# Masked value copies on ScalarE tile by tile, with new orders in the own rows' stage, the tail and at conditioning piece 3

## The chip, the cores and the metric

One Trainium2 chip, 8 NeuronCores, one launch; all cores run the same program on different data. A core has five engines that run side by side: TensorE (PE; PEld is its weight load), VectorE (DVE), ScalarE (ACT), GpSimd (POOL) and SyncE (SP), which issues the DMAs here. They wait for each other by counting semaphores; each engine takes its own instructions in order. The metric is the device time in microseconds of the slowest core.

## The reference

One layer of a streaming encoder for 2048 prompt rows and 32 sample rows of width 1024:

```
m = silu(c) @ w_ada + b_ada          -> shift1, scale1, gate1, shift2, scale2, gate2
h = LN0(x) * (1 + scale1) + shift1
[u | q | k | v] = h @ w_in           (512 channels each; 8 heads of 64)
a = trailing means of u (windows 2, 4, 8, 16) minus u, a linear map per group, a scale
s = stick-breaking attention of (q, k, v), strictly causal
x = LN1(alpha * x + gate1 * ([a | s] @ w_o))
h = LN0(x) * (1 + scale2) + shift2
x = LN2(alpha * x + gate2 * ((silu(h @ w_g) * (h @ w_u)) @ w_down))
```

Outputs are x, the new keys and values, and the last rows of u. In stick-breaking attention a weight is `beta[t,s]` times the product of `1 - beta[t,j]` over the keys between s and t, so each row of scores needs a running product.

## The kernel before

Every core projects keys and values for 2048 rows (the fourth block of 512 is the last prompt block on cores 0 to 3, the second once more on cores 4 to 7), and everything else for 260 rows of its own: two tiles of 128 prompt rows, one near the end of the prompt and one near its start, and 4 sample rows. Weights and activations of the large products are split into a high and a low fp16 half, three products for one.

Order is written out by hand. The list `ORDER` holds steps such as ("p", n, 0), projection job n; ("n", i, 0), normalise x tile i (on DVE, with two small steps on POOL for the root); ("t", b, k), turn chunk k of block b (PE transposes, ACT or DVE scales it). Every engine walks the same list and does its part of each step, so an engine that waits holds up all that stands behind in its list.

**Start.** The conditioning product comes in pieces of 256 columns (`ada_piece`, L1761), each from a DMA of 1 MB (`load_wada`). Pieces 0 to 3 end in the scale that the first block of x needs.

**Own rows' stage.** Jobs are numbered in `JOBS`: 0 to 3 keys and 4 to 7 values of block 1, 8 to 11 sample keys (L1840, 32 columns), 12 sample values (L1844), 13 to 16 queries (L1808), 17 to 20 u (L1811). A job writes one of four PSUM banks, so `project` waits until job p - 4 has been copied out (`wait_out`): values by DVE (L1203), keys, queries and u by ACT. Beside that, ACT scales the eight turned chunks of the own rows (L761, L763), forms the high halves of the own rows (`own_high` "ohi", L868), of the sample rows (`sample_high` "hs", L876) and of the q and u weights (`own_weights_high` "whi", L862), and their squared sums (L848); DVE forms the low halves (`own_low` L1312, `sample_low` L1317, `own_weights_low` "wlo" L1307), the weights' scales (`own_scale` "wsc", L1132 to L1301) and normalises the four tiles of the next block (`norm_x`, L1100 to L1112; "late"). Then PE turns that block (L1789).

**Change to attention.** After the last value job PE weighs the sample rows (L1968) and makes the first scores (`scores`, L2061). DVE makes two masked copies of the last four value tiles (L1417, L1419), which PE first reads at the fifth round of scores; it then copies PE's sample result (L1421), spreads a gate (L1428) and fills MIX (L1433), for which the second scores wait (`so_set`). SP stores the values after the second copy.

**Tail.** The down projection (L2296) runs in `DOWNS` order; the last job but two and one cover the sample rows and tile 1 (columns `REST`), the last two tile 0. ACT gates a job (L1033), PE turns it back (L2123), DVE adds it to x (`pair_residual`, L1687) and takes the statistics (L1691, L1694), POOL forms the root (L720, L721), DVE applies it with LN2's gain and bias and SP stores (L642). Tile 1 goes through ACT for the normalisation (L1083), for which POOL takes two further steps (L725, L726), and DVE follows with gain and bias (L1697, L1698). Tile 0 is last (L1724, L1728).

Of the kernel before, what the change touches and what calls it, by code (L numbers as in the profile page):

```python
# [16 lines left out]
ALU = mybir.AluOpType  # L17
# [6 lines left out]
KD = D // P  # L24
# [42 lines left out]
def encoder_step(nc, x_all, x_own, cache_k, cache_v, hist, cond, w_ada, b_ada, w_in, w_pool, pool_scale,  # L67
# [3 lines left out]
    with ctx:  # L71
# [208 lines left out]
        y_xhat = sem("y_xhat")  # L280
# [95 lines left out]
        ORDER += [("p", V0, 0), ("wsq", 1, 0), ("wsq", 1, 1), ("n", late[1], 0), ("n", late[2], 0), ("e", V0, 0), ("p", Q0, 0)]  # L376
        ORDER += [("wsc", 1, 0), ("whi", 1, 0), ("wlo", 1, 0), ("whi", 1, 1), ("wlo", 1, 1), ("n", late[3], 0)]
        ORDER += [("p", n, 0) for n in range(Q0 + 1, U0)]
# [107 lines left out]
        def _(sp):  # L486
# [17 lines left out]
            def load_wada(i):  # L504
                sp.dma_start(WADA[i].rearrange("p k n -> p (k n)"), w_ada[ADA_AT[i]]).then_inc(wada_in[i], 16)
# [14 lines left out]
            def store_v(b):  # L520
                c, n = (BLK * (b - 1), BLK) if b else (SEQ, TS)
                wait_out(sp, JOBS_TO[b] - 1)
                if b:
                    if b == NB:
                        sp.wait_ge(vb_set, 1)
# [121 lines left out]
        def _(pool):  # L647
# [69 lines left out]
            for i, t in enumerate(ENDS):  # L717
# [3 lines left out]
                ins = pool.tensor_tensor(st[0:n, 27:28], st[0:n, 26:27], small[0:n, 1:2], ALU.pow)  # L721
                if t == 1:

                    own.step(ins)
                    own.step(pool.tensor_tensor(st[0:n, 28:29], st[0:n, 24:25], st[0:n, 27:28], ALU.mult))  # L725
                    ins = pool.tensor_tensor(st[0:n, 29:30], st[0:n, 28:29], small[0:n, 14:15], ALU.mult)  # L726
                ins.then_inc(y_rstd, 1)

        @block.scalar
        def _(act):  # L730
# [344 lines left out]
            for i, (n, cols) in enumerate(DOWNS):  # L1075
# [15 lines left out]
        def _(v):  # L1091
# [217 lines left out]
            def own_low(g):  # L1309

                v.wait_ge(smp_hi, 1 + 2 * g)
# [1082 lines left out]
```

## Time and profile before

| what | us |
|---|---|
| median of 3 runs (lowest, highest) | 613.74 (613.51, 644.63) |
| the profiled execution's own time | 613.39 |
| its span on the slowest core, 6 (all cores 606.5 to 611.7) | 611.7 |
| busy on that core: PE, PEld, DVE, ACT, POOL | 559.1, 369.6, 390.1, 313.5, 127.0 |
| PE's share of the chain that ended last; DVE's; ACT's | 47%, 12%, 7% |

The span runs from the first to the last instruction of a core; the time also holds what lies around it, 1.7 us. A row of a timeline names start, length, engine, line, operation, output and inputs, shape and count, and in brackets how long the engine had been idle and what released it. Where one row holds several instructions their number stands behind the x.

### The profile page before, as it was taken

The page shows a single profiled execution, that of the slowest core. Times are in us where ns is not written, and L with a number is a line of the kernel's source. Part 1 is how long each engine was busy: PE and PEld are TensorE (multiplying, and loading weights), DVE is VectorE, ACT ScalarE, POOL GpSimd, SP SyncE. Part 2 cuts the span into 40 slices and gives each one's busy share as a digit, 9 for nine tenths or more (in the row PEclk, how much of TensorE's full clock was granted, in tenths as well). Part 3 has the DMA queues.
Part 4 walks back from the last instruction along what each step waited for, and adds up shares of the span by engine and source line. Part 5 has one row for each costly group of instructions (what it writes and reads, how often), then busy time and mean ns, then how long its engine had stood idle before and what let it go on. Part 6 is the DMA issues. An engine that isn't in the chain of part 4 may idle for free.

```text
span 611.7 us, 11752 instructions; the slowest of 8 cores (606.5 to 611.7 us)
## 1 busy us (share of the span) xinstructions
PE 559.1 (91%) x4913; PEld 369.6 (60%) x4913; DVE 390.1 (64%) x706; ACT 313.5 (51%) x415; POOL 127.0 (21%) x178
## 2 busy tenths in 40 slices
PE   0789989799999999999889999998999999999993
PEld 0444446564454445444457565558888888988893
DVE  4275565623674334316698887886977689767666
ACT  0184575541231113131377694356889898287841
POOL 2000100000100000400176755111433142610002
PEclk9999999999999999999999999999999999999997
DMA  7998612347565858412540520419667542525201
GB/s 236 323 336 273 218 28 77 100 139 233 192 200 213 268 213 248 139 51 88 190 155 2 208 70 1 133 45 329 213 244 260 179 167 70 194 93 190 96 2 71
DMA packets 21117, 99.24 MB, mean 162 GB/s; under 512 B 3072, under 2 KB 4160, under 8 KB 13512
## 3 DMA queue, kind: packets, MB, share of 16 engines
q1 hardware_dynamic: 21064, 98.48, 47.9%
q8 instruction: 39, 0.64, 0.5%
q14 instruction: 14, 0.11, 0.1%
HBM read 88.27 MB, written 10.21 MB: 161 GB/s over the span
## 4 chain that ended last, share of the span: by engine, by line
PE 47%; DVE 12%; ACT 7%; DMA 4%; issue 4%; POOL 2%; DVEq 0%; POOLq 0%; ACTq 0%
PE ps L1842 9%; PE ps L1840 7%; PE ps L2296 7%; PE ps L2260 6%; DVE work L1466 3%; PE ps L2087 3%; ACT work L958 3%; PE ps L2171 3%; DMA work<-w_ada 2%; PE ps L1761 2%; PE ps L2074 2%; PE ps L2061 2%; DVE work L1478 2%; DMA work<-w_gu 2%; PE ps L1789 1%
## 5 line engine op out<-in xcount | busy, mean ns | idle before, releaser
L2260 PE MATMUL ps<-work 128*128 128x260 f16 (+2 forms) x1296 | 120.0, 253 | 3.1 <-DVE work L1486 2.4
L2260 PEld LDWEIGHTS ps<-work 128*128 128x128 f16 x1296 | 105.2, 97 | 16.0 <-DVE work L1486 3.4
L1842 PE MATMUL ps<-work 128*128 128x512 f16 x384 | 87.6, 384 | 0.2 <-ACT work L802 0.2
L1840 PE MATMUL ps<-work 128*128 128x512 f16 x384 | 86.1, 379 | 1.7 <-DVE work L1266 1.6
L1842 PEld LDWEIGHTS ps<-work 128*128 128x128 f16 x384 | 37.5, 99 | 43.7 <-issue 1.9
L1840 PEld LDWEIGHTS ps<-work 128*128 128x128 f16 x384 | 36.5, 98 | 44.9 <-DVE work L1283 2.4
L2296 PE MATMUL ps<-work 128*128 128x132 f16 (+2 forms) x792 | 62.1, 238 | 1.0 <-DVE work L1642 0.5
L2296 PEld LDWEIGHTS ps<-work 128*128 128x128 f16 x792 | 55.7, 97 | 5.9 <-DVE work L1642 1.0
L1466 DVE SCALAR_TENSOR_TENSOR work<-work,scl 128x2048 f16<-128x2048 f32 x22 | 54.8, 2491 | 5.5 <-ACT work L958 5.4
L662 POOL TENSOR_TENSOR stat<-stat,small 128x1 f32<-128x1 f32 (+2 forms) x25 | 4.8, 191 | 227.3 <-DVE stat L1104 227.3
L948 ACT ACTIVATE work<-work 128x2048 f16<-128x2048 f32 x22 | 41.9, 1904 | 14.5 <-DMA work<-w_gu 14.5
L958 ACT ACTIVATE work<-work,scl 128x2048 f16<-128x2048 f32 x22 | 43.9, 1994 | 2.9 <-DVE inv L1460 2.9
L1761 PE MATMUL ps<-work,cond_t 128*32 128x256 f32 x384 | 28.5, 426 | 17.1 <-DMA work<-w_ada 16.4
L700 POOL TENSOR_TENSOR work<-work 128x1024 f32<-128x1024 f32 x20 | 43.6, 2182 | 2.1
L802 ACT ACTIVATE work<-ps,kbias,stat_y 128x512 f32<-128x512 f32 x16 | 12.1, 778 | 61.9 <-PE ps L1840 61.4
L1445 DVE TENSOR_TENSOR_SCAN work<-ps,carry,work 128x512 f32<-128x512 f32 x32 | 39.3, 1269 | 6.2 <-ACT ps L931 5.8
L929 ACT ACTIVATE work<-ps,z_scl 128x1024 f32<-128x1024 f32 x20 | 22.3, 1115 | 40.6 <-PE ps L2065 31.8
L756 ACT ACTIVATE work<-ps,mod_s 128x512 f16<-128x512 f32 x32 | 20.2, 689 | 42.3 <-PE ps L1789 42.3
L1100 DVE BATCH_NORM_STATS2 stat<-work 128x6 f32<-128x512 f32 (+2 forms) x25 | 17.2, 689 | 29.2 <-DMA work<-x_all 29.0
L1266 DVE SCALAR_TENSOR_TENSOR work<-ps,mod_s,work 128x512 f16<-128x512 f32 x32 | 22.4, 745 | 17.8 <-ACT work L756 17.7
L1478 DVE SCALAR_TENSOR_TENSOR work<-work,scl 128x1408 f16<-128x1408 f32 x16 | 26.9, 1709 | 7.0 <-ACT work L1013 6.9
L1761 PEld LDWEIGHTS ps<-work,cond_t 128*32 128x32 f32 x384 | 11.2, 117 | 32.4 <-issue 20.6
(267 smaller groups left out, 856.9 us busy)
## 6 DMA issues: line engine op xcount, KB each, us to landing
work<-w_ada SPq DMA_DIRECT2D x24, 1024.0 KB, 8.0
work<-w_gu SPq DMA_DIRECT2D x22, 1024.0 KB, 5.7
work<-w_down SPq DMA_DIRECT2D x8, 1408.0 KB, 9.8
work<-x_all SPq DMA_DIRECT2D x16, 512.0 KB, 8.3
work<-w_in SPq DMA_DIRECT2D x2, 2048.0 KB, 23.6
kt_out<-work SPq DMA_DIRECT2D x4, 1024.0 KB, 10.1
v_out<-work SPq DMA_DIRECT2D x4, 1024.0 KB, 11.6
work<-w_o SPq DMA_DIRECT2D x1, 4096.0 KB, 15.6
```

Source lines behind the costliest of these rows:

```text
L700: pool.tensor_tensor(AB[u % 4], AB[u % 4], row[:, :, 1:1 + BLK], ALU.mult).then_inc(prod_set, 1)
L948: act.activation(junk, graw(j), ACT.Square, accum_out=acc[:, SLAB + j:SLAB + j + 1]).then_inc(acc_set, 1)
L958: act.activation(ghl(j)[:, 0].rearrange("p w k n -> p (w k n)"), graw(j), ACT.Identity, scale=scl[:, SLAB + j:SLAB + j + 1]).then_inc(gu_h ...
L1266: v.scalar_tensor_tensor(h[:, k, 1, :], ps[:, turn_bank(blk, k), :], mod_s[:, k, 0:1], h[:, k, 0, :], ALU.mult, ALU.subtract).then_inc(a_l ...
L1445: v.tensor_tensor_scan(stick(u)[:, e, BLK - 1::-1], ps[:, 2 * (u % 2) + e, 511::-1], AB[u % 4][:, e, :], 1.0 if t == FLEX else carry[:, t, ...
L1466: v.scalar_tensor_tensor(lo, graw(j), scl[:, SLAB + j:SLAB + j + 1], hi, ALU.mult, ALU.subtract).then_inc(gu_lo, 1)
L1478: v.scalar_tensor_tensor(lo, WD[n % 3][:, P * j0:P * j1], scl[:, DOWN + n:DOWN + n + 1], hi, ALU.mult, ALU.subtract).then_inc(wd_lo, 1)
L1761: mm = pe.matmul(ps[at:at + TS, 3, 0:256], cond_t[:, k, w0:w0 + TS], w[:, k, :], start=(i == i0 and k < 4), stop=(i == i1 - 1 and k >= 4))
L1840: mm = pe.matmul(ps[:, bank, 0:BLK if b else TS], WKHL[:, wh, i, k, :], h[:, k, xh, :], **se)
L1842: mm = pe.matmul(ps[:, bank, :], h[:, k, xh, cols], WVHL[:, wh, k, :], **se)
L2260: mm = pe.matmul(ps[:, 2 * (u % 3) + w, cols], ghl(j)[:, wh, w, k, :], H2[:, k, xh, cols], start=(k == 0 and (wh, xh) == (0, 0)), stop=(k ...
L2296: mm = pe.matmul(ps[:, DOWN_BANKS[i % 4], cols], WDHL[n % 3][:, wh, j, :], HHL[:, j, xh, cols], start=(j == 0 and (wh, xh) == TERMS[0]), s ...
```

## The change

- The two masked copies leave DVE. `masked_values(i)` on ACT makes both for one tile as soon as DVE has copied it out; the steps ("va", i, 0) stand behind the last block's jobs. SP and PE wait for four increments of `vb_set` in place of one.
- Own rows' stage: ACT scales chunks 4 to 7 before it forms the high halves of the first q weights and of the first own rows; the sample rows' halves come before both. The normalisation of the third late tile goes behind the scale of the u weights, and the two halves of those weights are parted by a query job's copy. The counts in `own_low`, `sample_low` and `project` follow.
- Tail: tile 1 no longer goes through ACT; DVE applies mean and gain to the sample rows and tile 1 as soon as their statistics are there, then root and bias. Tile 0 takes mean and gain ahead of the root as well. POOL loses L725 and L726.
- Piece 3 of the conditioning weights is loaded in two halves, and PE waits for the second at its fifth chunk.

```diff
@@ ORDER, own rows' stage
-        ORDER += [("t", 0, k) for k in range(4)] + [("p", 6, 0), ("e", 5, 0), ("wsc", 0, 0), ("whi", 0, 0), ("wlo", 0, 0)]
-        ORDER += [("ohi", 0, 0), ("olo", 0, 0)]
-        ORDER += [("t", 0, k) for k in range(4, KD)] + [("p", 7, 0), ("e", 6, 0), ("hs", 0, 0), ("e", 7, 0)]
+        ORDER += [("t", 0, k) for k in range(4)] + [("p", 6, 0), ("e", 5, 0), ("wsc", 0, 0)]
+        ORDER += [("t", 0, k) for k in range(4, KD)] + [("p", 7, 0), ("e", 6, 0), ("hs", 0, 0)]
+        ORDER += [("whi", 0, 0), ("wlo", 0, 0), ("e", 7, 0), ("ohi", 0, 0), ("olo", 0, 0)]
...
@@ load_wada
+                w, n = WADA[i].rearrange("p k n -> p (k n)"), 256 * KD // (2 if i == 3 else 1)
+                sp.dma_start(w[:, 0:n], w_ada[ADA_AT[i]][:, 0:n]).then_inc(wada_in[i], 16)
+                if i == 3:
+                    sp.dma_start(w[:, n:2 * n], w_ada[ADA_AT[i]][:, n:2 * n]).then_inc(ada_rest, 16)
@@ ACT
+            def masked_values(i):
+                v_i = V[:, NT - 4 + i, :]
+                wait_out(act, JOBS_TO[NB] - 4 + i)
+                act.wait_ge(s_mm, 2)
+                act.activation(VA[:, i, :], v_i, ACT.Identity, scale=qpos_t[:, 4:5]).then_inc(va_set, 1)
+                act.wait_ge(va_set, i + 1)
+                act.activation(v_i, v_i, ACT.Identity, scale=qpos_t[:, 5:6]).then_inc(vb_set, 1)
@@ ACT, down projection
-                if i == len(DOWNS) - 1:
-                    act.wait_ge(y_rstd, 2)
-                    act.activation(X1[1], X1[1], ACT.Identity, scale=stat_y[:, 1, 27:28],
-                                   bias=stat_y[:, 1, 29:30]).then_inc(y_xhat, 1)
@@ DVE
-            last_v = V[:, NT - 4:NT, :]
-            v.tensor_scalar(VA, last_v, qpos_t[:, 4:5], None, ALU.mult).then_inc(va_set, 1)
-            v.wait_ge(va_set, 1)
-            v.tensor_scalar(last_v, last_v, qpos_t[:, 5:6], None, ALU.mult).then_inc(vb_set, 1)
...
+            v.wait_ge(y_aggr, 2)
+            for t in ENDS[:2]:
+                own.done(v.scalar_tensor_tensor(x, x, st[0:n, 24:25], LN2[0][0:n, :], ALU.subtract, ALU.mult))
+            for i, t in enumerate(ENDS[:2]):
+                v.wait_ge(dve, own.n - 1 + i)
+                v.wait_ge(y_rstd, i + 1)
+                v.scalar_tensor_tensor(x, x, st[0:n, 27:28], LN2[1][0:n, :], ALU.mult, ALU.add).then_inc(y_done[t], 1)
             pair_residual(PAIRS - 1, ENDS[2:])
-            v.wait_ge(y_rstd, 3)
+            v.wait_ge(y_aggr, 3)
             for cols in halves:
                 own.done(v.scalar_tensor_tensor(x, x, st[:, 24:25], LN2[0][:, cols], ALU.subtract, ALU.mult))
+            v.wait_ge(y_rstd, 3)
...
```

VectorE in the own rows' stage, after the scale of the q weights; before, then now (line numbers of the changed kernel are up to 12 higher; L1203 or L1210 copies value jobs 6 and 7 out):

```order
L1307 SCALAR_TENSOR_TENSOR work<-work,stat_y 128x2048 [waits w_hi]
L1312 SCALAR_TENSOR_TENSOR work<-work,scl 128x4x305 [waits smp_hi]
L1203 SCALAR_TENSOR_TENSOR work<-ps,fac,work 128x512 [waits bias_set,proj_mm]
L1206 SCALAR_TENSOR_TENSOR work<-work,k_scl 128x512 [waits k_hi]
L1317 SCALAR_TENSOR_TENSOR smp_hl<-work,scl,smp_hl 128x8x32 [waits smp_hi]
L1203 SCALAR_TENSOR_TENSOR work<-ps,fac,work 128x512 [waits bias_set,proj_mm]
L1206 SCALAR_TENSOR_TENSOR work<-work,k_scl 128x512 [waits k_hi]
L1312 SCALAR_TENSOR_TENSOR work<-work,scl 128x4x305 [waits smp_hi]
L1307 SCALAR_TENSOR_TENSOR work<-work,stat_y 128x2048 [waits w_hi]
```

```order
L1210 SCALAR_TENSOR_TENSOR work<-ps,fac,work 128x512 [waits bias_set,proj_mm]
L1213 SCALAR_TENSOR_TENSOR work<-work,k_scl 128x512 [waits k_hi]
L1324 SCALAR_TENSOR_TENSOR smp_hl<-work,scl,smp_hl 128x8x32 [waits smp_hi]
L1314 SCALAR_TENSOR_TENSOR work<-work,stat_y 128x2048 [waits w_hi]
L1210 SCALAR_TENSOR_TENSOR work<-ps,fac,work 128x512 [waits bias_set,proj_mm]
L1213 SCALAR_TENSOR_TENSOR work<-work,k_scl 128x512 [waits k_hi]
L1319 SCALAR_TENSOR_TENSOR work<-work,scl 128x4x305 [waits smp_hi] x2
L1314 SCALAR_TENSOR_TENSOR work<-work,stat_y 128x2048 [waits w_hi]
```

The first low half of the q weights (128x2048) moved from the front to between the sample rows' low half and the copy of value job 7, and the first low half of the own rows moved behind that copy.

VectorE a little later, from the second late tile (x_in1; now the fifth row on) to the low halves of the u weights; before, then now:

```order
L1100 BN_STATS stat<-work 128x6 [waits x_in1]
L1103 BN_STATS stat<-work 128x6
L1104 BN_AGGR stat<-stat 128x2 [waits dve_steps]
L1112 TENSOR_SCALAR work<-work,stat 128x1024 [waits a_rstd]
L1209 TENSOR_SCALAR work<-ps,fac 32x512 [waits proj_mm]
L1132 TENSOR_SCALAR small<-ps 128x1 [waits knorm_mm]
L1134 TENSOR_SCALAR stat_y<-small 128x1 [waits dve_steps]
L1136 TENSOR_SCALAR stat_y<-small 128x1
L1301 TENSOR_TENSOR stat_y<-stat_y,inv 128x1 [waits dve_steps]
L1307 SCALAR_TENSOR_TENSOR work<-work,stat_y 128x2048 [waits w_hi] x2
```

```order
L1216 TENSOR_SCALAR work<-ps,fac 32x512 [waits proj_mm]
L1139 TENSOR_SCALAR small<-ps 128x1 [waits knorm_mm]
L1141 TENSOR_SCALAR stat_y<-small 128x1 [waits dve_steps]
L1143 TENSOR_SCALAR stat_y<-small 128x1
L1308 TENSOR_TENSOR stat_y<-stat_y,inv 128x1 [waits dve_steps]
L1107 BN_STATS stat<-work 128x6 [waits x_in1]
L1110 BN_STATS stat<-work 128x6
L1111 BN_AGGR stat<-stat 128x2 [waits dve_steps]
L1119 TENSOR_SCALAR work<-work,stat 128x1024 [waits a_rstd]
L1314 SCALAR_TENSOR_TENSOR work<-work,stat_y 128x2048 [waits w_hi] x2
```

The scale of the u weights now comes ahead of a tile's normalisation, which stands between it and the low halves that wait for ACT's high ones.

VectorE in the tail, from the statistics of the sample rows and tile 1 to the residual of tile 0; before, then now:

```order
L1694 BN_AGGR stat_y<-stat_y 4x2 [waits dve_steps]
L1691 BN_STATS stat_y<-work 128x6 [waits res2_set]
L1694 BN_AGGR stat_y<-stat_y 128x2 [waits dve_steps]
L1714 SCALAR_TENSOR_TENSOR work<-work,stat_y 4x1024 [waits y_rstd]
L1715 SCALAR_TENSOR_TENSOR work<-work,stat_y 4x1024 [waits dve_steps]
L1697 TENSOR_TENSOR work<-work 128x1024 [waits y_xhat]
L1698 TENSOR_TENSOR work<-work 128x1024 [waits dve_steps]
L1687 SCALAR_TENSOR_TENSOR work<-work,ps 128x256 [waits dn_tr]
```

```order
L1696 BN_AGGR stat_y<-stat_y 4x2 [waits dve_steps]
L1693 BN_STATS stat_y<-work 128x6 [waits res2_set]
L1696 BN_AGGR stat_y<-stat_y 128x2 [waits dve_steps]
L1714 SCALAR_TENSOR_TENSOR work<-work,stat_y 4x1024 [waits y_aggr]
L1714 SCALAR_TENSOR_TENSOR work<-work,stat_y 128x1024
L1720 SCALAR_TENSOR_TENSOR work<-work,stat_y 4x1024 [waits y_rstd,dve_steps]
L1720 SCALAR_TENSOR_TENSOR work<-work,stat_y 128x1024 [waits y_rstd,dve_steps]
L1689 SCALAR_TENSOR_TENSOR work<-work,ps 128x256 [waits dn_tr]
```

There are four large instructions before and after; the first of them no longer waits for POOL, and none waits for ACT.

## Rows read from the trace of the kernel before

**Rows 1.** Spans and mean granted clock, two of the cores.

```profile
core 1: 609.9 us, clock 0.994
core 6: 611.7 us, clock 0.992
```

**Rows 2.** Core 6, stretches: length, busy us of each engine, PEclk, DMA share, GB/s.

```profile
88.80:93.10 4.30, 4.30 (x15) 1.64 (x14) 2.50 (x4) 2.79 (x7) 0.00 (x0) 0.60 0.73 231
...
113.50:118.90 5.40, 3.47 (x24) 2.18 (x24) 4.41 (x5) 1.97 (x8) 0.74 (x2) 1.00 0.36 33
```

**Rows 3.** Timeline of core 2, own rows' stage: start, us, engine, line.

```profile
87.08 0.51 PE L1789 MATMUL ps<-ident,work 128*128 128x128 f32 x3 [1.53 <-ACT work L763]
...
88.19 2.75 PE L1842 MATMUL ps<-work 128*128 128x512 f16 x12
...
89.79 0.54 ACT L876 ACTIVATE smp_hl<-work,scl 128x256 f16<-128x256 f32 x1
...
90.63 0.48 DVE L1317 SCALAR_TENSOR_TENSOR smp_hl<-work,scl,smp_hl 128x256 f16<-128x256 f32 x1
91.03 0.74 DVE L1203 SCALAR_TENSOR_TENSOR work<-ps,fac,work 128x512 f32<-128x512 f32 x1
91.25 2.55 PE L1840 MATMUL ps<-smp_hl,work 128*128 128x32 f16 x96 [0.31 <-DVE smp_hl L1317]
...
93.73 5.35 PE L1844 MATMUL ps<-work,smp_hl 128*32 128x512 f16 x24
...
99.53 0.69 DVE L1100 BATCH_NORM_STATS2 stat<-work 128x6 f32<-128x512 f32 x1
...
107.16 3.90 ACT L862 ACTIVATE work<-work,stat_y 128x2048 f16<-128x2048 f32 x2 [4.63 <-DVE stat_y L1301]
109.20 4.62 DVE L1307 SCALAR_TENSOR_TENSOR work<-work,stat_y 128x2048 f16<-128x2048 f32 x2 [2.07 <-ACT work L862]
...
111.70 1.73 PE L1811 MATMUL ps<-work 128*128 128x305 f16 x12 [1.80 <-ACT work L784]
...
113.73 0.69 DVE L1100 BATCH_NORM_STATS2 stat<-work 128x6 f32<-128x512 f32 x1
...
117.05 1.09 PE L1789 MATMUL ps<-ident,work 128*128 128x128 f32 x8 [1.44 <-DVE work L1112]
```

**Rows 4.** Timeline of core 6, the second half of value job 7.

```profile
88.84 4.44 PE L1842 MATMUL ps<-work 128*128 128x512 f16 x12
```

**Rows 5.** Timeline of core 6, change to attention.

```profile
295.27 2.79 PE L1968 MATMUL ps<-work 128*32 128x128 f32 x80
...
296.71 1.28 DVE L1417 TENSOR_SCALAR work<-work,qpos_t 128x2048 f32<-128x2048 f32 x1
...
299.23 0.42 DVE L1421 COPY work<-ps 128x256 f32<-128x256 f32 x1
...
300.92 0.82 PE L2061 MATMUL ps<-work 64*128 64x512 f16 x6 [0.78 <-DVE small L1436]
```

**Rows 6.** Timeline of core 6, tail.

```profile
597.70 1.27 DVE L1714 SCALAR_TENSOR_TENSOR work<-work,stat_y 4x1024 f32<-4x1024 f32 x1 [0.33 <-POOL stat_y L721]
597.90 1.49 POOL L721 TENSOR_TENSOR stat_y<-stat_y,small 128x1 f32<-128x1 f32 x1
...
601.91 1.23 DVE L1697 TENSOR_TENSOR work<-work 128x1024 f32<-128x1024 f32 x1 [1.64 <-ACT work L1083]
602.19 0.33 PE L2123 MATMUL ps<-ident,work 128*128 128x128 f32 x1 [0.49 <-ACT work L1033]
...
604.32 0.41 DVE L1687 SCALAR_TENSOR_TENSOR work<-work,ps 128x256 f32<-128x256 f32 x1
...
605.84 0.55 POOL L721 TENSOR_TENSOR stat_y<-stat_y,small 128x1 f32<-128x1 f32 x1
606.42 1.42 DVE L1724 SCALAR_TENSOR_TENSOR work<-work,stat_y 128x512 f32<-128x512 f32 x2 [0.94 <-POOL stat_y L721]
```

**Rows 7.** Timeline of core 3, conditioning piece 3.

```profile
25.14 1.35 PE L1761 MATMUL ps<-work,cond_t 128*32 128x256 f32 x16 [0.21 <-DMA work<-w_ada]
```

More of the change, by code:

```diff
@@ L371, in encoder_step @@
         ORDER += [("wsq", 0, 0), ("p", 4, 0), ("wsq", 0, 1), ("p", 5, 0), ("e", 4, 0), ("n", late[0], 0)]
-        ORDER += [("t", 0, k) for k in range(4)] + [("p", 6, 0), ("e", 5, 0), ("wsc", 0, 0), ("whi", 0, 0), ("wlo", 0, 0)]
-        ORDER += [("ohi", 0, 0), ("olo", 0, 0)]
-        ORDER += [("t", 0, k) for k in range(4, KD)] + [("p", 7, 0), ("e", 6, 0), ("hs", 0, 0), ("e", 7, 0)]
+        ORDER += [("t", 0, k) for k in range(4)] + [("p", 6, 0), ("e", 5, 0), ("wsc", 0, 0)]
+        ORDER += [("t", 0, k) for k in range(4, KD)] + [("p", 7, 0), ("e", 6, 0), ("hs", 0, 0)]
+        ORDER += [("whi", 0, 0), ("wlo", 0, 0), ("e", 7, 0), ("ohi", 0, 0), ("olo", 0, 0)]
         ORDER += [("p", n, 0) for n in range(JOBS_TO[1], V0)] + [("ohi", 1, 0), ("olo", 1, 0), ("whi", 0, 1), ("wlo", 0, 1)]
-        ORDER += [("p", V0, 0), ("wsq", 1, 0), ("wsq", 1, 1), ("n", late[1], 0), ("n", late[2], 0), ("e", V0, 0), ("p", Q0, 0)]
-        ORDER += [("wsc", 1, 0), ("whi", 1, 0), ("wlo", 1, 0), ("whi", 1, 1), ("wlo", 1, 1), ("n", late[3], 0)]
-        ORDER += [("p", n, 0) for n in range(Q0 + 1, U0)]
+        ORDER += [("p", V0, 0), ("wsq", 1, 0), ("wsq", 1, 1), ("n", late[1], 0), ("e", V0, 0), ("p", Q0, 0)]
+        ORDER += [("wsc", 1, 0), ("n", late[2], 0), ("whi", 1, 0), ("wlo", 1, 0), ("p", Q0 + 1, 0), ("whi", 1, 1)]
+        ORDER += [("wlo", 1, 1), ("n", late[3], 0)]
+        ORDER += [("p", n, 0) for n in range(Q0 + 2, U0)]
         for i in range(4):
@@ L408, in encoder_step @@
                     ORDER.append(("s", i - 1, 0))
+                if b == NB and i > 4:
+                    ORDER.append(("va", i - 5, 0))
+        ORDER.append(("va", 3, 0))
         FLEX, NEAR, FARQ = 2, 1, 0
@@ L524, in store_v @@
                     if b == NB:
-                        sp.wait_ge(vb_set, 1)
+                        sp.wait_ge(vb_set, 4)
                     sp.dma_start(v_out[c:c + n, :].rearrange("(i p) c -> p i c", p=P),
@@ L720, in _ @@
                 own.step(pool.tensor_tensor(st[0:n, 26:27], st[0:n, 25:26], small[0:n, 0:1], ALU.add))
[L721 to L727, printed above, removed]
+                pool.tensor_tensor(st[0:n, 27:28], st[0:n, 26:27], small[0:n, 1:2], ALU.pow).then_inc(y_rstd, 1)
         @block.scalar
@@ L921, in _ @@
                     sample_sigmoids(a - 1)
+                elif what == "va":
+                    masked_values(a)
             def break_stick(u):
@@ L1309, in own_low @@
             def own_low(g):
-                v.wait_ge(smp_hi, 1 + 2 * g)
+                v.wait_ge(smp_hi, 2 + g)
                 v.scalar_tensor_tensor(HOL[g][:, :, 1, 0:NU], H_OWN[:, 4 * g:4 * g + 4, 0:NU], scl[:, HS:HS + 1],
@@ L1315, in sample_low @@
             def sample_low():
-                v.wait_ge(smp_hi, 2)
+                v.wait_ge(smp_hi, 1)
                 v.scalar_tensor_tensor(smp_hl[:, :, 1, :], H_OWN[:, :, C_SMP:NC_OWN], scl[:, HS:HS + 1],
@@ L1414, in _ @@
             v.wait_ge(s_mm, 2)
-            v.wait_ge(vals_out, sum(job[0] == "v" for job in JOBS))
-            last_v = V[:, NT - 4:NT, :]
-            v.tensor_scalar(VA, last_v, qpos_t[:, 4:5], None, ALU.mult).then_inc(va_set, 1)
-            v.wait_ge(va_set, 1)
-            v.tensor_scalar(last_v, last_v, qpos_t[:, 5:6], None, ALU.mult).then_inc(vb_set, 1)
             v.wait_ge(so_mm, 1)
@@ L1759, in ada_piece @@
                 for k in range(KD):
+                    if (i, k) == (3, KD // 2):
+                        pe.wait_ge(ada_rest, 16)
                     at = TS * (k % 4)
@@ L1820, in project @@
                 if b == 0:
-                    pe.wait_ge(smp_lo, 2)
+                    pe.wait_ge(smp_lo, 1)
                 elif p:
@@ L2217, in _ @@
                         pe.wait_ge(gate_set, 1)
-                        pe.wait_ge(vb_set, 1)
+                        pe.wait_ge(vb_set, 4)
                     weigh(m - 4)
```

16 lines of the change are left out of this document (5 added, 11 removed).

## The prediction, as put on record before the run

> **What bounds the kernel now.** I read four views, in this order. The busy shares of the page say that PE is the bound over the span (559.1 of 611.7 us) and that it has the largest part of the chain that ended last, so a change is worth what PE's waits give back, plus what the tail has behind PE's last product. The spans of the cores come second, because the metric is the slowest one: core 6 has 611.7 us, core 1 609.9 [rows 1]. Third, the granted clock by stretches: core 6 fell to a mean of 0.60 of full speed for 4.3 us in the own rows' stage [rows 2], and its 12 matmuls there took 4.44 us [rows 4] where core 2's took 2.75 [rows 3]. So a part of core 6's distance to the others lies in the very stage that is reordered. Last, the timelines of the four places. The same idle times stand on all cores in the own rows' stage, and I work it out on core 2, whose clock did not fall: PE waits 1.53 us for ACT at 87.08, 1.80 at 111.70 and 1.44 for DVE at 117.05 [rows 3]. At the change to attention PE waits 0.78 us for DVE [rows 5]. In the tail DVE waits 1.64 us for ACT and 0.94 for POOL [rows 6], behind PE's last turn.
>
> **Own rows' stage, first half.** ACT no longer forms two high halves before it scales chunks 4 and 5, so the wait of 1.53 us goes, and one of about a quarter of a microsecond behind it. The sample rows' high half moves from 89.79 to about 88.0, DVE's low half from 90.63 to 88.85, the first sample key job from 91.25 to 89.5 [rows 3]. What is late next: the q weights' first high half (half of the 3.90 us for two [rows 3]) now runs on ACT from 88.4 to 90.4, DVE's low half of it (2.3, half of 4.62) from 90.4 to 92.7, and only behind that, in DVE's new order, comes the copy of value job 7 (0.74), done at 93.45. The fourth sample key job writes the bank of job 7. PE reaches it at 89.5 + three quarters of 2.55 = 91.4 and has to wait until 93.5: **a new wait of 2.1 us**. The sample values job then starts at 94.1 against 93.73 before. The first half thus gains nothing on core 2, it loses 0.4: the wait has moved, not gone. DVE is put back alike, since the second own-row half waits on ACT behind the last sample key copy: the late tiles start at 99.9 against 99.53.
>
> **Own rows' stage, second half.** Before, DVE went through two late tiles (each 3.2), the sample values' copy and the u scale, then sat idle 2.07 us until ACT had made the first high half, and made both low halves (4.62) [rows 3]. Now the scale comes one tile earlier, ACT's high half runs beside that tile, and the 2.07 us go. The last late tile starts at 113.73 + 0.4 - 2.07 = 112.05, and PE's turns at 117.05 - 1.7 = 115.35. Is PE there by then? The query jobs end 0.4 later than before, 109.9 + 0.4 = 110.3; the first u job then has its first low half (two tiles, copy and scale 7.6, low half 2.3, from 99.9 on: 109.8), waits little for the second at 112.05 and ends at 113.8. So the DVE chain decides, with about 1.6 us of room on PE. **I take 1.6 us.** Ends: 2.07 if the first half costs nothing; 0.8 if PE comes out of the new wait at the lower clock, loses the 1.69 us that rows 3 and 4 show between them, and delays the first query job, for whose squared sums DVE's scale waits.
>
> **The clock on core 6.** If PE has no idle at 87, the stretch at the lower clock has lost its cause. It costs 4.44 - 2.75 = 1.69 us [rows 3, 4], of which the 0.31 us that PE waits there on a core at full clock was hidden. I take 1.2, with ends of 0 and 1.4. Against a new fall behind the new wait speaks that a wait of 1.80 us at 111.70 [rows 3] leaves the next stretch at 1.00, on core 6 too [rows 2].
>
> **Masked copies.** DVE loses two instructions of 1.28 us [rows 5]. That isn't what the end gains. PE's sample product ends at 295.27 + 2.79 = 298.06, so DVE's copy of it moves from 299.23 to 298.2, 1.0 us up. But PE turns that copy back only behind its first scores, which the change doesn't move, and DVE's fill of MIX, for which the second scores wait, comes behind that turn. So less than PE's whole wait of 0.78 us goes [rows 5]: **I take about half, 0.35 us**, ends 0.2 and 0.78. ACT makes eight copies of 512 columns; by half of 3.90 us for 2048 [rows 3] one is under 1 us. Six lie beside earlier value jobs, where ACT has only short copies. The last two run from 296.1, when DVE has copied the last tile, to at most 298.1; the instruction queued behind them, the first scores' sigmoid, is wanted when these are done, not before 298.06 + 0.82 = 298.9 [rows 5]. If that cover were gone, each microsecond beyond would be one for the chain. SP stores the values some 1.5 us earlier, behind the load of w_o; nothing waits for either there.
>
> **Tail.** PE's last turn is done at 602.19 + 0.33 = 602.52, but DVE takes its result only at 604.32, behind tile 1's gain and bias (two of 1.23) that had waited 1.64 us for ACT [rows 6]. Now DVE starts four instructions of 1.27 when the statistics are there (597.70 less its wait of 0.33) and is through at 602.5: the residual moves up by 1.77 us. From there to the root's use were 2.10 us, with 0.94 idle for POOL; tile 0's mean and gain (1.42 for two) now fill that, and POOL's two steps (about 0.9 with the hand-over) run beside them: up to 0.88 more. So 2.65 us at most. The rows hold one thing against it: POOL's L721 took 0.55 us with DVE idle and 1.49 beside a DVE instruction with two tensor inputs [rows 6]. With 0.94 more, POOL is 0.4 late for tile 0, and up to 0.5 for tile 1 in the block of four. **I take 2.2 us**, ends 1.7 and 2.65. ACT's gate of the last job loses the instruction ahead of it, which ended about when the product did: nothing.
>
> The Trainium skill says in GPSIMD Engine Reference, Key points, that GpSimd shares its SBUF interfaces with VectorE and contends with VectorE instructions that have two SBUF inputs. By that rule the early starts are paid for in part, as the 1.49 us agree; what a complete hold would make of it is the first rival.
>
> **Piece 3.** Only on core 3 did PE wait for it at all, 0.21 us [rows 7]; the second half lands no sooner than the whole did. Gain 0 to 0.2. One more DMA issue on SP puts the key weights' issues back by about half a microsecond, which they spend in a full queue anyway: down to -0.2. I take 0.
>
> **Sum.** On core 6: 1.6 + 1.2 + 0.35 + 2.2 = 5.35 us. The profiled execution took 613.39, so 608.0; it stands 0.35 below the median of the runs shown, 613.74, which makes **608.4**. Core 1 without the clock's part gains 4.15 and ends at 605.7 of span against core 6's 606.35, so the slowest core stays the same. With all ends together it would be 606.6 or 611.2.
>
> **Rivals.**
> 1. *POOL is held by DVE altogether.* POOL's steps then wait for DVE's early instructions to end and cost about 0.9 us behind them, for tile 1 and again for tile 0. The residual would come at 603.4, 0.9 earlier than before, and behind it nothing would be won: 1.3 less than I take, 609.7. For it: 1.49 against 0.55 [rows 6]. Against it: that L721 began and ended while DVE still had work, so it isn't held altogether.
> 2. *The clock falls behind the new wait of 2.1 us on the slowest core, or the time won is lost again in a later wait for conditioning weights.* Core 6 then keeps 1.2 of its 2.8 us: 610.0. For it: 1.53 us were enough on core 6 [rows 2, 4]. Against it: PE's room of 1.6.
> 3. *The new order gains nothing in the own rows' stage and at attention*, since the copy of job 7 comes later than I have it: only the tail is left, 611.5.
> 4. *Slower.* The clock falls at the new wait and stays low through the sample values (5.35) and the query jobs (from 99.1 to 109.9): 16.2 us at half speed. Past PE's 1.6 of room and the 5.35 won, the kernel is slower as soon as more than 7 us are lost; the full 16.2 would give 623. For it: the wait lies where core 6's clock fell before [rows 2]. Against it: that fall lasted 4.3 us and cost 1.69.
>
> **How the numbers follow.** Forecast 0.62, rival 1 0.12, rival 2 0.14, rival 3 0.07, rival 4 0.02; 0.03 is left for more than the sum's upper end. The range takes in nearly all of the sum's ends and rivals 1 and 2: 607.0 to 610.9. It leaves out rivals 3 and 4 and a part of the tails. Two per cent, about what a measurement of this kernel tells from no change, is 12 us: no case reaches it, so faster 0.01, same 0.98, slower 0.01.
>
> **What would show it.** PE's wait for ACT at 87 gone; a wait of about 2 us, ended by DVE's value copy, before the fourth sample key job; ACT's high half of the u weights beside a late tile, and PE's turns 1.6 us earlier on a core with full clock; core 6 at 1.00 near 89; the second scores 0.35 us closer to the sample product; L1689 of tile 0 right behind PE's last turn, with two of DVE's early instructions beside POOL's last two steps. Wrong would be: a clock below 1.00 behind the new wait, ACT's copies still running when the first scores are there, POOL ending after DVE's early instructions by more than 0.5 us, or a slowest core whose loss lies between 120 and 290.

## The result, and the profile after

The changed kernel takes 608.86 us (median of 608.65, 608.78, 608.94 and 609.35) against 613.51 and 613.74 before: a ratio of 0.9923, with a 95% interval of 0.9900 to 0.9947. That is less than 2%, and more than nothing. Cores whose clock was lower throughout an execution, and the times of such executions, are left out of all comparisons here; the other cores are called undisturbed.

| | before | after |
| --- | --- | --- |
| profiled execution, us | 613.39 | 608.65 |
| its span, slowest core | 611.7 (core 6) | 606.9 (core 3) |
| PE busy | 559.1 | 559.1 |

The spans by core of the changed kernel, with the mean granted clock:

```profile
core 0: 606.8 us, clock 0.991
core 1: 602.4 us, clock 0.994
core 2: 602.8 us, clock 0.995
core 3: 606.9 us, clock 0.995
core 4: 605.7 us, clock 0.993
core 5: 603.0 us, clock 0.995
core 6: 602.5 us, clock 0.995
core 7: 606.2 us, clock 0.995
```

Core 6, the slowest before [rows 1], is now among the fastest, and four cores stand some 3 to 4 us behind the other four. To see what the change did apart from that, I cut the timelines into stretches between landmarks on PE. Within one kernel a stretch repeats to 0.06 us on every core, the last one to 0.2, unless the clock falls in it or a transfer is late. These are the stretches that changed (us, the value common to the undisturbed cores; in the own rows' stage, before, to those without a fall of the clock, and after, to those where it fell as on core 2):

| from, to | before | after | gain |
| --- | --- | --- | --- |
| first key matmul, first sample key job | 59.19 | 57.38 | 1.81 |
| to the first sample values matmul | 2.48 | 4.77 | -2.29 |
| to the first query matmul | 5.29 | 6.97 | -1.68 |
| to the first u matmul | 12.67 | 10.71 | 1.96 |
| to the first turn behind it | 5.36 | 3.75 | 1.61 |
| **own rows' stage, sum** | **84.99** | **83.58** | **1.41** |
| first scores, second scores | 2.91 | 2.17 | 0.74 |
| to the first slab of the hidden layer | 108.83 | 109.29 | -0.46 |
| PE's end, end of the program | 9.18 | 6.85 | 2.33 |

Together 4.02 us on such a core. With the length of the clock's fall the own rows' stage differs between the cores after the change: it takes 83.38 us on core 7 and 84.31 on core 0. The spans of the four faster cores fell from 606.5–607.6 to 602.4–603.0, which is about this sum; the rest lies in the first loads, which differ from core to core.

**The own rows' stage** on core 2 of the changed kernel, PE's timeline (start, length, line, idle before and what ended it):

```profile
86.22 2.75 PE L1848 MATMUL ps<-work 128*128 128x512 f16 x12
89.70 1.95 PE L1846 MATMUL ps<-smp_hl,work 128*128 128x32 f16 x72 [0.73 <-DVE smp_hl L1324]
93.77 0.77 PE L1846 MATMUL ps<-smp_hl,work 128*128 128x32 f16 x24 [2.12 <-DVE work L1210]
94.47 7.04 PE L1850 MATMUL ps<-work,smp_hl 128*32 128x512 f16 x24
115.90 1.09 PE L1795 MATMUL ps<-ident,work 128*128 128x128 f32 x8 [0.45 <-DVE work L1119]
```

The wait of 1.53 us for ACT [rows 3] is gone, and in its place stands one of 2.12 us ahead of the fourth sample key job, for DVE's copy of value job 7. Behind it the 24 sample values matmuls take 7.04 us where they took 5.35. The stretches of the same core say why (start:end, length, busy us of each engine, PEclk, DMA share, GB/s):

```profile
89.60:91.60 2.00, 1.90 (x72) 1.88 (x72) 0.90 (x1) 2.00 (x3) 0.00 (x0) 1.00 1.03 422
93.80:98.00 4.20, 4.20 (x34) 1.99 (x35) 3.48 (x4) 3.43 (x4) 0.00 (x0) 0.64 0.00 0
98.00:101.40 3.40, 3.40 (x15) 1.32 (x13) 3.40 (x3) 3.31 (x3) 0.00 (x0) 0.94 0.02 5
```

PE's granted clock fell to a mean of 0.64 in the second stretch, between the two levels of 1.2 and 2.4 GHz. It did so behind this wait on all 8 cores. VectorE's idle times in the stage, same core:

```profile
90.70 2.35 DVE L1314 SCALAR_TENSOR_TENSOR work<-work,stat_y 128x2048 f16<-128x2048 f32 x1 [1.14 <-ACT work L863]
96.10 1.49 DVE L1319 SCALAR_TENSOR_TENSOR work<-work,scl 128x1220 f16<-128x1220 f32 x1 [0.33 <-ACT work L869]
97.98 2.35 DVE L1314 SCALAR_TENSOR_TENSOR work<-work,stat_y 128x2048 f16<-128x2048 f32 x1 [0.39 <-ACT work L863]
102.71 0.81 DVE L1119 TENSOR_SCALAR work<-work,stat 128x1024 f32<-128x1024 f32 x1 [0.93 <-POOL stat L670]
104.35 0.16 DVE L1139 TENSOR_SCALAR small<-ps 128x1 int32<-128x1 int32 x1 [0.19 <-PE ps L1884]
107.33 0.81 DVE L1119 TENSOR_SCALAR work<-work,stat 128x1024 f32<-128x1024 f32 x1 [0.93 <-POOL stat L670]
115.03 0.81 DVE L1119 TENSOR_SCALAR work<-work,stat 128x1024 f32<-128x1024 f32 x1 [0.93 <-POOL stat L670]
```

The 2.07 us for ACT [rows 3] are gone. The last row releases PE's turn at 115.90. The row at 104.35 shows that the slow clock reaches this chain: VectorE's scale of the u weights waits for PE's squared sums (L1884), which stand behind the first query job and so behind the sample values. On core 0 the clock was low for longer, the sample values took 7.70 us, and the same wait is 0.84 us:

```profile
106.59 0.16 DVE L1139 TENSOR_SCALAR small<-ps 128x1 int32<-128x1 int32 x1 [0.84 <-PE ps L1884]
```

The first turn comes there 84.31 us behind the first key matmul, against 83.58 on core 2.

**The change to attention**, core 2, PE and then DVE:

```profile
292.24 0.82 PE L2067 MATMUL ps<-work 64*128 64x512 f16 x6
294.41 0.82 PE L2067 MATMUL ps<-work 64*128 64x512 f16 x6 [0.59 <-DVE small L1438]
298.29 0.82 PE L2067 MATMUL ps<-work 64*128 64x512 f16 x6 [0.74 <-DVE work L1447]
```

```profile
295.90 4.57 DVE L1447 TENSOR_TENSOR_SCAN work<-ps,work 128x512 f32<-128x512 f32 x4 [1.55 <-ACT ps L943]
```

The second scores come 0.74 us nearer to the first, but DVE's first scan stands 3.66 us behind the first scores as it did before (295.90 less 292.24), because ACT's two steps on the first scores lie between. The third scores now wait 0.74 us for that scan. So 0.46 of the 0.74 us are given back.

**The tail**, core 2, DVE and then POOL:

```profile
590.80 2.50 DVE L1714 SCALAR_TENSOR_TENSOR work<-work,stat_y 4x1024 f32<-4x1024 f32 x2
593.23 1.27 DVE L1720 SCALAR_TENSOR_TENSOR work<-work,stat_y 4x1024 f32<-4x1024 f32 x1
595.01 1.28 DVE L1720 SCALAR_TENSOR_TENSOR work<-work,stat_y 128x1024 f32<-128x1024 f32 x1 [0.52 <-POOL stat_y L728]
596.22 0.41 DVE L1689 SCALAR_TENSOR_TENSOR work<-work,ps 128x256 f32<-128x256 f32 x1
597.43 1.44 DVE L1727 SCALAR_TENSOR_TENSOR work<-work,stat_y 128x512 f32<-128x512 f32 x2
598.78 1.40 DVE L1732 SCALAR_TENSOR_TENSOR work<-work,stat_y 128x512 f32<-128x512 f32 x2
```

```profile
591.04 2.32 POOL L727 TENSOR_TENSOR stat_y<-stat_y,small 128x1 f32<-128x1 f32 x1
593.43 1.48 POOL L728 TENSOR_TENSOR stat_y<-stat_y,small 128x1 f32<-128x1 f32 x1
597.74 0.87 POOL L728 TENSOR_TENSOR stat_y<-stat_y,small 128x1 f32<-128x1 f32 x1
```

Tile 0's residual follows PE's last turn (which ended at 595.9) by 0.3 us instead of 1.8 [rows 6], and tile 0's gain no longer waits for POOL. But POOL's addition for tile 1 took 2.32 us beside DVE's two early instructions, and DVE paid 0.52 of that.

### The profile page after: what moved, and what is told of

The parts are those of the page before. It is cut to its first block, busy times and chain, and to the rows that moved or that the text cites. A ratio compares the mean times of both kernels' runs of the same rounds, so it can differ in the third digit from the quotient of the medians.

```text
span 606.9 us, 11763 instructions; the slowest of 8 cores (602.4 to 606.9 us)
## 1 busy us (share of the span) xinstructions
PE 559.1 (92%) x4913; PEld 370.7 (61%) x4913; DVE 387.8 (64%) x704; ACT 318.2 (52%) x422; POOL 128.1 (21%) x176
## 4 chain that ended last, share of the span: by engine, by line
PE 55%; DVE 13%; ACT 8%; issue 4%; DMA 3%; POOL 2%; DVEq 0%; ACTq 0%
PE ps L1848 10%; PE ps L1846 10%; PE ps L2302 7%; PE ps L2266 6%; DVE work L1468 3%; PE ps L2093 3%; ACT work L970 3%; PE ps L2177 3%; PE ps L1767 2%; PE ps L2080 2%; PE ps L1795 2%; PE ps L2067 2%; DMA work<-w_gu 2%; DVE work L1480 2%; PE ps L1817 2%
## 5 line engine op out<-in xcount | busy, mean ns | idle before, releaser
L719 POOL TENSOR_TENSOR work<-work 128x260 f32<-128x260 f32 (+2 forms) x23 | 16.3, 708 | 69.2 <-DVE work L1657 68.9
```

## The experiments

**The parts alone.** Three kernels are the kernel before with one part of the change; a fourth is the changed kernel without the split of piece 3.

```
own_alone:    ORDER of the own rows' stage; own_low and sample_low count
              smp_hi in the new order; sample key jobs wait for smp_lo 1
copies_alone: - DVE's two copies of last_v    + masked_values(i) on ACT
tail_alone:   - ACT's X1[1] normalisation, with_gains, POOL's two extra steps
              + DVE's early instructions behind y_aggr
no_piece3:    - the second transfer of piece 3 and the wait for ada_rest
```

> The kernel before with the own rows' stage in the new order alone. First theory, the parts add up: from the first key matmul to the first turn behind the queries 84.99 us fall to 83.58 on cores without a fall of the clock in the middle of it, by 2.6 on those with one; attention and tail as before; the time 1.4 to 2.6 us under the kernel before (611 to 612). Second theory, the slowest core's gain is the other parts' (the wait of 2.12 us and the clock that falls behind it eat the own stage's): the time stays within 0.5 us of the kernel before, and the copies and the tail alone give the 4.7 us between them.

> The kernel before with the masked copies of the last four value tiles on ACT alone. First theory: from the first scores to the first slab 111.74 us become 111.46 (0.74 less from the first scores to the second, 0.46 more behind them), the time 0.3 us less. Second theory, as the prediction had it: all of the wait that falls reaches the end, 0.74 us. Own stage and tail as before in both.

> The kernel before with the new tail alone. First theory: from TensorE's last matmul to the end 9.18 us become 6.85, and the time is 2.3 us less, whatever core is the slowest (611.2). Second theory, the tail gains only because the cores arrive otherwise: less than 1.5 us of it.

> The changed kernel with piece 3 loaded in one transfer and waited for once, as before. First theory, piece 3 is worth nothing: the same time as the changed kernel within 0.3 us (608.6 to 609.2), the wait ahead of piece 3 0.2 to 0.6 us longer and taken back by a later wait for the key weights. Second theory: 0.2 to 0.5 us slower, on every core.

Measured on the undisturbed cores (us):

| stretch | before | own alone | copies alone | tail alone | after |
| --- | --- | --- | --- | --- | --- |
| own rows' stage, clock not fallen before its sample jobs | 84.99 | 83.3 to 84.4 | 84.98 | 84.99 | 83.4 to 84.3 |
| first scores to first slab | 111.74 | 111.74 | 111.46 | 111.74 | 111.46 |
| PE's end to the end | 9.18 | 9.2 | 9.2 | 6.8 | 6.85 |

Each part gives alone, in its own stretch, what it gives in the whole: the first theory, for all three. The whole times are too few for intervals, and decide nothing by themselves: 609.7, 611.8 and 612.3 for the own stage alone, 612.5 and 614.3 for the copies, 609.7 for the tail, against one of 612.8 for the kernel before on that chip. The fall of the clock ahead of the sample jobs (60.40 instead of 59.19 in the first stretch) is in the three kernels with the old order on 2, 5 and 3 cores, and on no undisturbed core of any kernel with the new one. Without the split of piece 3 the time was 607.2, 607.6 and 608.8, on another chip than the 608.86. The first key matmul came at 30.7 to 33.4 us after the start, in the changed kernel at 31.5 to 33.8; that spread hides any effect of the split. Over all traces of this case the mean is 32.1 us without it (five kernels) and 32.2 with it (eight). So its price is settled to about a microsecond only, without a sign that it gains: neither theory is decided.

**Who sets the first turn?** Two theories were left for the own rows' stage: that VectorE's chain sets the first turn and the slow clock lies in PE's room, or that the wait and the slow clock ate the gain. Two kernels take one suspect away each.

```
 bank_early
-        ORDER += [("whi", 0, 0), ("wlo", 0, 0), ("e", 7, 0), ("ohi", 0, 0), ("olo", 0, 0)]
+        ORDER += [("e", 7, 0), ("whi", 0, 0), ("wlo", 0, 0), ("ohi", 0, 0), ("olo", 0, 0)]
 keep_warm, in project(p), ahead of the wait for the bank
+                if p == V0 - 1:
+                    for _ in range(38):
+                        pe.matmul(ps[:, 0, 0:P], ident_b[:, :], ident_b[:, :], start=True, stop=True)
```

> The changed kernel with 38 matmuls of 128x128 in bf16 on data that nobody reads, in the wait ahead of the fourth sample key job: the wait stays, TensorE does not stand idle in it. Both theories: the first sample value job takes 5.3 us at the full clock instead of 6.97. First theory (VectorE's chain sets the first turn): the first turn comes only 0.2 us earlier, and TensorE waits about 2 us ahead of it instead of 0.45: the fall of the clock cost next to nothing. Second theory (the fall cost what it shows): 1.7 us earlier.

> The changed kernel with DVE's eviction of the last value job ahead of its low weights, so that the fourth sample key job finds its bank free. Both theories: the wait of 2.12 us is gone and the first sample value job takes 5.3 us again instead of 6.97. First theory (VectorE's chain sets the first turn): the low weights that follow end 1.25 us earlier, the first turn comes 1.2 us earlier (83.58 to 82.3 us behind the first key matmul), and TensorE waits some 2 us ahead of it instead of 0.45. Second theory (the wait and the clock that falls behind it are what ate the own stage's gain): the turn comes 3 to 3.8 us earlier.

PE's timeline of keep_warm, core 2:

```profile
89.69 1.95 PE L1849 MATMUL ps<-smp_hl,work 128*128 128x32 f16 x72 [0.73 <-DVE smp_hl L1324]
91.49 2.28 PE L1803 MATMUL ps<-ident_b 128*128 128x128 bf16 x38
93.75 0.97 PE L1849 MATMUL ps<-smp_hl,work 128*128 128x32 f16 x24
94.66 5.35 PE L1853 MATMUL ps<-work,smp_hl 128*32 128x512 f16 x24
115.81 1.09 PE L1795 MATMUL ps<-ident,work 128*128 128x128 f32 x8 [1.44 <-DVE work L1119]
```

Here the added matmuls fill the wait, the fourth sample key job starts at the same moment as in the changed kernel, and the sample values take 5.35 us again. The first turn comes 83.50 us behind the first key matmul, against 83.58, and PE waits 1.44 us ahead of it instead of 0.45. So of the 1.69 us by which the fall lengthens the sample values, only 0.08 show at the turn here, near the first theory. A little more is the fall's: the added matmuls end the fourth sample key job 0.20 us later, and VectorE's wait for ACT at its second own-row half grows from 0.33 to 0.53, while its wait of 0.19 for the squared sums is gone. Without the fall the turn would thus come some 0.2 us earlier on core 2, and then VectorE sets it.

The expectation that nothing else moves held on this core alone. On the seven others PE stood still another 0.73 to 2.37 us within the fourth sample key job, for nothing that the profile shows (1.82 on core 0, 2.31 on core 3); on core 0 the turn came at 85.3, 1.7 us later than in the changed kernel on core 2. That job itself is thus on VectorE's chain: ACT copies its result before it makes the second own-row half, for which DVE waits (the 0.33 us at 96.10 above). The clock held on cores 0, 1, 2 and 5, and on all four PE waits 1.44 us for VectorE ahead of the turn; on the other four it fell behind the standstill. The whole kernel took 612.4 us, which these standstills spoil.

The fall is not always as cheap as on core 2. Five kernels here have this order of the stage (after, after_again, own_alone, no_piece3, early_held). On their 36 undisturbed cores the turn comes at 83.35 to 84.54 us, and it is late by what VectorE waits for the squared sums: not at all at 83.35, 0.18 to 0.19 us at 83.6, 1.08 at 84.54. On 12 of the 36 it comes behind 84.0. So the two chains run level: VectorE's would set the turn at about 83.35, and PE's, through the squared sums, makes it up to 1.2 us later where the clock is low for longer.

PE's timeline of bank_early, core 2:

```profile
89.32 2.55 PE L1846 MATMUL ps<-smp_hl,work 128*128 128x32 f16 x96 [0.73 <-DVE smp_hl L1324]
92.33 5.35 PE L1850 MATMUL ps<-work,smp_hl 128*32 128x512 f16 x24 [0.46 <-ACT work L806]
113.64 1.09 PE L1795 MATMUL ps<-ident,work 128*128 128x128 f32 x8 [1.45 <-DVE work L1119]
```

The wait of 2.12 us is gone, the clock holds, and the queries start 3.4 us earlier; but the first turn comes only 1.88 us earlier (81.70), and PE waits 1.45 us for VectorE there. The first theory's mechanism stands, its 1.2 us were too small. Of the 1.88, VectorE is 0.70 ahead when it starts the own rows' low halves, and gains 0.89 over them, since the fourth sample key job, earlier now, releases ACT, and the waits of 0.33 and 0.39 us for ACT go; the rest comes at the squared sums, for which it no longer waits.

**VectorE's waits for POOL.** Three times VectorE stood 0.93 us between a tile's statistics and its normalisation.

```
 stats_apart: norm_x in two entries, "ns" (statistics) and "nf" (the rest)
-  ("olo", 1, 0), ("whi", 0, 1), ("wlo", 0, 1), ... ("n", late[1], 0), ("e", V0, 0)
-  ("wsc", 1, 0), ("n", late[2], 0), ... ("wlo", 1, 1), ("n", late[3], 0)
+  ("olo", 1, 0), ("ns", late[1], 0), ("whi", 0, 1), ("wlo", 0, 1), ... ("ns", late[2], 0), ("nf", late[1], 0), ("e", V0, 0)
+  ("wsc", 1, 0), ("ns", late[3], 0), ("nf", late[2], 0), ... ("wlo", 1, 1), ("nf", late[3], 0)
```

> The changed kernel with the statistics of the last three own tiles' rows moved ahead of the VectorE work before them, so that VectorE does not stand and wait for POOL's step three times 0.93 us. First theory: VectorE's chain is 2 us or more shorter, TensorE's wait of 0.45 us ahead of the first turn and that of VectorE for the second weights' norm go, the turn comes 0.4 to 0.6 us earlier, where TensorE's own chain with the wait of 2.12 us and the slow clock takes over. Second theory (TensorE's chain sets the turn already): less than 0.2 us.

The stretch from the first u matmul to the turn fell from 3.75 to 3.14 us on all 8 cores, PE's wait of 0.45 us is gone, and PE's work goes straight into the turn: 0.61 us, the first theory. VectorE, now ahead, waits longer for PE's squared sums (core 2, DVE; the fall of the clock was longer there than in the changed kernel):

```profile
104.49 0.16 DVE L1142 TENSOR_SCALAR small<-ps 128x1 int32<-128x1 int32 x1 [0.80 <-PE ps L1887]
```

**Both, and a step more.** The third kernel is the changed one again, on the same chip.

```
 sample_first: bank_and_stats, and
-   ("p", 7, 0), ("e", 6, 0), ("hs", 0, 0)]
+   ("p", 7, 0), ("hs", 0, 0), ("e", 6, 0)]
```

> The changed kernel again, beside the next two on one chip. From the first key matmul to the first turn 83.6 us, from the first scores to the first slab 111.46 us, behind TensorE's last matmul 6.85 us; 4 to 5 us under the kernel before.

> The changed kernel with the last value job's eviction ahead of the low weights and the statistics moved ahead of the work before them. First theory (VectorE's chain set the first turn, and each of the two edits took from that chain): neither chain waits for the other, TensorE's own work sets the turn, the parts of the two single runs add up: 57.38, 3.01, 5.28, 10.71 and 3.14, or 79.5 us behind the first key matmul, 4.1 us before the changed kernel's; the time 4 us under the changed kernel's and some 8.5 under the kernel before. Second theory (the gains overlap): 81.1 us, what the larger of the two gives and little more.

> As the run before, and the sample rows' split ahead of the eviction of the last value job but one, on ACT and VectorE. First theory: TensorE's wait of 0.73 us ahead of the first sample key job falls to 0.1 or less, a wait of up to 0.5 comes ahead of the third or fourth, the first turn comes 0.2 to 0.7 us earlier (78.8 to 79.3). Second theory: the eviction that goes behind is waited for in full, and the turn comes at 79.5 or later.

The changed kernel took 607.9 us there, in a single execution, against 611.5 to 612.7 in ten of the kernel before. With both edits the time is 603.1 to 605.6 (median of four 603.84; ratio to before 0.9869, interval 0.9855 to 0.9883). PE's timeline of it, core 2:

```profile
88.78 2.55 PE L1849 MATMUL ps<-smp_hl,work 128*128 128x32 f16 x96 [0.73 <-DVE smp_hl L1327]
91.79 5.35 PE L1853 MATMUL ps<-work,smp_hl 128*32 128x512 f16 x24 [0.46 <-ACT work L806]
110.94 1.04 PE L1798 MATMUL ps<-ident,work 128*128 128x128 f32 x8
```

The first turn comes at 79.54 us with no wait ahead of it, on all 8 cores alike: 4.04 us before the changed kernel's, the 79.5 of the first theory. The two gains alone were 1.88 and 0.61; together they are more, because each edit alone handed the turn to the other chain: in bank_early PE waits 1.45 us for VectorE, in stats_apart VectorE waits for PE. This version beats both kernels. (One execution each, beside 610.7 for the kernel before, had given 605.2 for bank_early, 607.0 for stats_apart and 607.7 for early_held.)

In sample_first the wait of 0.73 us went, but one of 1.23 for ACT's copies (L806) came ahead of the sample values: the turn at 79.75, and on two cores, where the clock fell behind that wait, at 81.3 and 81.5. Second theory; 603.9 to 605.8 us, no gain over the version before it.

**POOL beside VectorE in the tail.**

```
 early_held
-            v.wait_ge(y_aggr, 2)
+            v.wait_ge(y_rstd, 2)
```

> The changed kernel with VectorE's two early instructions of the tail held until POOL's steps for both tiles are done. First theory (POOL's steps are slow because VectorE's two-input instructions run beside them): POOL's addition takes about 0.2 us instead of 2.32 and its power 0.55 instead of 1.49, and the last part from TensorE's end to the end of the program is 0.3 to 0.9 us longer than 6.85, since VectorE starts later. Second theory (they are slow for another reason): POOL's steps stay at 2 and 1.5 us, and the end is 2 us or more later.

POOL and then DVE, core 2:

```profile
591.11 0.18 POOL L727 TENSOR_TENSOR stat_y<-stat_y,small 128x1 f32<-128x1 f32 x1
591.37 0.55 POOL L728 TENSOR_TENSOR stat_y<-stat_y,small 128x1 f32<-128x1 f32 x1
```

```profile
591.95 2.47 DVE L1714 SCALAR_TENSOR_TENSOR work<-work,stat_y 4x1024 f32<-4x1024 f32 x2 [1.11 <-POOL stat_y L728]
594.35 2.46 DVE L1720 SCALAR_TENSOR_TENSOR work<-work,stat_y 4x1024 f32<-4x1024 f32 x2
596.74 0.40 DVE L1689 SCALAR_TENSOR_TENSOR work<-work,ps 128x256 f32<-128x256 f32 x1
```

With VectorE held, POOL's two steps take 0.18 and 0.55 us instead of 2.32 and 1.48. The first theory. The end is 7.25 to 7.39 us behind PE's instead of 6.85: starting early beside POOL costs POOL 3.1 us and still wins 0.4 to 0.5. In the changed kernel the addition ended at 593.36, 0.06 us behind the second of VectorE's early instructions, and the power at 594.91, 0.41 us behind the third, which fits a POOL that is held until a VectorE instruction ends. For tile 0 the power ended at 598.61 while the second instruction of VectorE's pair still ran (to 598.87), so there it was held for one at most. The Trainium skill says so in SBUF — State Buffer, SBUF: two separate sides: VectorE (where an instruction has two SBUF inputs) and GpSimd share a pair of ports as an exclusive lock for a whole instruction. The trace agrees, and shows more: the addition seems to have been held for two of VectorE's instructions in a row, 2.32 us against 0.18.

## Why the prediction was right or wrong, point by point

- **The number.** 608.4 predicted, 608.86 measured, inside the range. The place of the gain was right for all three parts. The fall of the clock and the choice of the slowest core failed as steps, and POOL's slowing was put at a third of its size; the number is nearer than they deserve. It came out by luck in one part: the fastest core's span fell by 4.1 us, and the slowest now stands 4.5 us behind it, where it stood 5.2. Three of the prediction's own signs of being wrong showed: a clock of 0.64 behind the new wait, POOL's last step for tile 1 ending 1.6 us behind VectorE's two early instructions, and a slowest core with a loss between 120 and 290 (1.0 us).
- **Own stage, the new wait.** Right in place, cause and size: 2.1 us foreseen, 2.12 measured, the sample values 0.48 us later against 0.4.
- **Own stage, "no new fall of the clock". This step failed.** I argued from a wait of 1.80 us at 111.70 that left the clock at 1.00 [rows 2, 3]. The nearer row was core 6's fall behind 1.53 and 0.26 us at this very place [rows 2, 4]. The clock fell on every core, as rival 2 had it, and the queries start 2.2 us later instead of 0.4. The sum had the fall at nothing. It cost some 0.2 us on core 2 and up to 1.2 elsewhere, by the way that the prediction names for its lower end of 0.8: VectorE's scale waits for the first query job's squared sums. Rival 2's price of 610.0 did not follow, since most of the 1.69 us lay in the room of 1.6 that the prediction had given PE.
- **Own stage, the size.** 1.6 taken, 1.41 measured on core 2, 0.68 on core 0. On core 2 the late tiles start 0.47 us later, against the 0.4 foreseen, and VectorE then waits 0.19 for the squared sums: of the 2.07 us that went, these two leave 1.41. "The DVE chain decides" holds for a PE whose clock stays up (keep_warm, bank_early); as the kernel ran, PE's chain came last by the 0.19, on core 0 by 0.84.
- **Core 6's clock.** The old fall is gone, and where it was, 1.21 us are won, as taken (1.2).
- **Core 6 stays the slowest: this step failed too.** Core 6 fell by 9.1 us, not 5.35. Besides 2.63 in the own stage, 0.3 at attention and 2.2 in the tail, it won some 4 us in stretches that the change doesn't touch: first loads 0.7, 2.7 between the first turn and the first scores, where PE had waited 1.7 us for conditioning weights, and 0.6 in the hidden layer and behind it. Other cores lose the like: core 3 lies 4.1 us behind core 2 with 1.4 at the first key matmul, and 1.0 and 1.9 in two stretches with the waits below. The waits of core 3, PE, from 120 to 292 and from 406 to 536 (line waited for: us in total, times, longest):

```profile
PE ps L1767 <- DMA work<-w_ada: 1.0, 1, 1.0
...
PE ps L1776 <- ACT work L960: 2.1, 2, 1.7
```

  Core 2 has no such wait for w_ada and 0.4 us of the second. Every execution of either kernel has such late cores, other ones each time, mostly one of each pair of neighbours (0 or 1, 2 or 3, and so on, as in the spans above); in ten executions of the kernel before, the fastest core had 605.0 to 606.0 and the slowest 609.7 to 611.0. So the slowest core's distance was not core 6's property, and I should have priced the change on a core without such waits and added the distance anew: 606.5 - 4.15 + 5.2, which by the time outside the span gives 609.2. The measured time is 0.35 below that. What decides which core is late stays open. The Trainium skill says in the first line of HBM Reference that pairs of cores share that memory. That would fit, and no run here tests it.
- **Masked copies.** 0.35 taken, 0.28 measured, but not for the reason given. The prediction put the limit ahead of the second scores, which would come 0.35 us closer to the sample product; they came 0.74 closer, and 0.46 of that went again behind them, at DVE's first scan, which stands behind ACT's steps on the first scores. The size was near by chance. ACT was through 1.75 us before it was wanted.
- **Tail.** 2.2 taken, 2.33 measured. POOL was slowed by 3.1 us where I had reckoned 0.94: rival 1 had the mechanism, a hold for whole instructions, and I the price. VectorE paid 0.52 for tile 1, just over the 0.5 I had allowed, not rival 1's 0.9, since three of its four instructions of the block ran meanwhile; for tile 0 the hold (0.87 for the power) cost no wait.
- **Piece 3.** No gain to be seen, as taken; not settled below a microsecond.
- **Rival 3** (only the tail gains) and **rival 4** (slower) fell: the own stage gives 0.6 to 1.6 us alone, and the query jobs took 10.7 us on all 8 cores, so they ran at the full clock.

## What to carry to other kernels

A reordering is worth what the chain that ends last gives up. A slow clock or a wait on the other engine is free only as long as its room lasts: here 1.69 us of slow clock cost some 0.2, and what other cores had beyond the 1.69 went to the end in full. Take the wait away on one engine, and look at once at who ends last there, and what it hands to the other engine on the way. When two chains run nearly level, improve both in one step, since each alone only shows the other (1.88 and 0.61 us alone, 4.04 together). Where the slowest of several cores makes the time, price a change on a core without chance waits, and carry the slowest core's distance as a number of its own.

## What the runs showed of the hardware that was not expected

- POOL's addition of 128x1 took 2.32 us beside two VectorE instructions with two tensor inputs, and 0.18 with VectorE idle; its power 1.48 against 0.55.
- PE's granted clock fell behind the wait of 2.12 us on all 8 cores, and behind one of 1.23 on two of 8 cores; it held at 1.00 behind 1.45 at 113.64 of bank_early. With 38 matmuls of no use in the 2.12 us it held on core 2; of the seven cores where PE stood still behind them, it held on those with 0.73, 0.73 and 1.82 us and fell on those with 1.77, 1.77, 2.31 and 2.37. So the length of one wait alone does not tell.
- PE stood still for 0.73 to 2.37 us 12 matmuls behind the 38 added ones, on 7 of 8 cores, with no releaser in the profile. The cause is open.
